# Attention heads of the first block handled one by one, or two at a time

**Profile.** How to read it: one execution, slowest core, us unless ns; L and a number is a source line. 1 busy time by engine, 2 the same in 40 slices (tenths; PEclk the granted TensorE clock), 3 DMA queues, 4 the chain that set the end, 5 groups by cost and what they waited for, 6 DMA issues and landing times.

```text
span 1675.7 us, 29602 instructions
## 1 busy us (share of the span) xinstructions
PE 1581.5 (94%) x11741; PEld 1492.5 (89%) x11741; DVE 1005.2 (60%) x1811; ACT 835.7 (50%) x1540; POOL 394.4 (24%) x392
## 2 busy tenths in 40 slices
PE   5799999999998999998989799999999999899999
PEld 5687888887887999997878699999999998699999
DVE  5666666676756755548543466655555555666653
ACT  4546655546646444434554454444444445564442
POOL 2442233441313211111111242111222120142200
PEclk9899999999999999999998899999999999899999
DMA  6333344433333555643233155555555554255564
GB/s 207 107 104 103 125 131 138 146 102 114 114 120 120 189 176 166 183 162 124 88 107 113 58 183 177 176 170 174 181 175 172 168 179 157 76 164 189 181 192 132
DMA packets 73946, 244.77 MB, mean 146 GB/s; under 512 B 9168, under 2 KB 12496, under 8 KB 73808
## 3 DMA queue, kind: packets, MB, share of 16 engines
q1 hardware_dynamic: 73808, 242.87, 45.1%
HBM read 241.79 MB, written 1.05 MB: 145 GB/s over the span
## 4 chain that ended last, share of the span: by engine, by line
PE 44%; DVE 3%; ACT 1%; issue 1%; DMA 1%; POOL 0%; SPq 0%; DVEq 0%; ACTq 0%
PE bank L1452 14%; PE bank L1453 14%; PE bank L1454 14%; PE bank L1599 1%; DVE w_lo L1763 1%; ACT prob L1705 1%; DMA ev_decay<-in_decay 1%; DVE prob L1754 0%; DVE od_run L2010 0%; PE bank L1535 0%; PE bank L1529 0%; PE bank L1483 0%; ACT w_hi L1611 0%; POOL whole L2045 0%; DVE prob L1890 0%
## 5 line engine op out<-in xcount | busy, mean ns | idle before, releaser
L1452 PE MATMUL bank<-xa_hi,w_hi 128*128 128x272 f32 (+1 forms) x2136 | 629.6, 295 | 17.3 <-DVE w_lo L1763 14.7
L1763 DVE TENSOR_TENSOR w_lo<-w_raw,w_hi 128x1024 fp32r<-128x1024 f32 (+2 forms) x472 | 576.7, 1227 | 72.4 <-ACT w_hi L1611 71.8
L1454 PE MATMUL bank<-xa_hi,w_lo 128*128 128x272 f32 (+1 forms) x2136 | 618.3, 289 | 0.0
L1453 PE MATMUL bank<-xa_lo,w_hi 128*128 128x272 f32 (+1 forms) x2136 | 618.2, 289 | 0.0
L1611 ACT ACTIVATE w_hi<-w_raw 128x1024 fp32r<-128x1024 f32 (+2 forms) x472 | 471.8, 1005 | 127.8 <-PE bank L1454 114.5
L1452 PEld LDWEIGHTS bank<-xa_hi,w_hi 128*128 128x128 f32 x2136 | 410.2, 192 | 30.7 <-DVE w_lo L1763 17.7
L1453 PEld LDWEIGHTS bank<-xa_lo,w_hi 128*128 128x128 f32 x2136 | 409.6, 192 | 0.6
L1454 PEld LDWEIGHTS bank<-xa_hi,w_lo 128*128 128x128 f32 x2136 | 409.7, 192 | 0.0
L1452 PE MATMUL bank<-ffn_hi,w_hi 128*128 128x272 f32 (+1 forms) x704 | 201.7, 287 | 0.0
L1453 PE MATMUL bank<-ffn_lo,w_hi 128*128 128x272 f32 (+1 forms) x704 | 201.3, 286 | 0.0
L1454 PE MATMUL bank<-ffn_hi,w_lo 128*128 128x272 f32 (+1 forms) x704 | 200.9, 285 | 0.0
(11 more groups left out here) (324 smaller groups left out, 2138.9 us busy)
## 6 DMA issues: line engine op xcount, KB each, us to landing
w_raw<-in_ffn_in SPq DMA_DIRECT2D x176, 512.0 KB, 3.9
w_raw<-in_ffn_out SPq DMA_DIRECT2D x64, 512.0 KB, 3.6
w_raw<-in_w_in SPq DMA_DIRECT2D x48, 512.0 KB, 3.7
w_raw<-in_ev_in SPq DMA_DIRECT2D x41, 512.0 KB, 3.7
w_raw<-in_ffn_out SPq DMA_DIRECT2D x32, 384.0 KB, 4.0
w_raw<-in_w_out SPq DMA_DIRECT2D x16, 512.0 KB, 3.7
w_raw<-in_od_in SPq DMA_DIRECT2D x10, 512.0 KB, 3.9
w_raw<-in_w_xk SPq DMA_DIRECT2D x8, 512.0 KB, 3.6
```

The costliest lines, as they stand in the source:

```text
L1452: eng.matmul(o, w_h, a_h, start=first, stop=False)
L1453: eng.matmul(o, w_h, a_l, start=False, stop=False)
L1454: return eng.matmul(o, w_l, a_h, start=False, stop=last)
L1763: eng.tensor_tensor(st.dst, st.src, st.hi.bitcast(F32), ALU.subtract).then_inc(S["lo"], 1)
```

**Starting point.**

- median of 3 runs: 1672.24 us (1671.88 to 1674.04)
- the profiled execution's own time: 1677.59 us
- its span: 1675.7 us
- mean granted TensorE clock: 0.966
- PE busy: 1581.5 us (94%)
- DVE busy: 1005.2 us (60%)
- ACT busy: 835.7 us (50%)
- POOL busy: 394.4 us (24%)

**Task.**

```python
SEQ = 256; DEPTH = 2; D_MODEL = 1024
MOBA_HEADS = 6; DIFF_HEADS = 4; SB_HEADS = 6

def diff_attention(q, k, v, lam, head_norm_g, lam_init):
        ...
        sc = jnp.einsum('bhqd,bhkd->bhqk', qi, k).astype(jnp.float32) * scale
        mask = kpos[None, :] <= (q0 + jnp.arange(Q_BLOCK))[:, None]
        p = jax.nn.softmax(jnp.where(mask, sc, -jnp.inf), axis=-1).reshape(b, h, 2, Q_BLOCK, s)
        a = p[:, :, 0] - lam * p[:, :, 1]
        return jnp.einsum('bhqk,bhkd->bhqd', a.astype(v.dtype), v)

def stick_breaking_attention(q, k, v):
        ...
        z = jnp.einsum('bhqd,bhkd->bhqk', qi, k).astype(jnp.float32) * scale
        mask = kpos[None, :] < (q0 + jnp.arange(Q_BLOCK))[:, None]
        log_beta = jax.nn.log_sigmoid(z)
        log_1m_beta = jnp.where(mask, log_beta - z, 0.0)
        between = lax.cumsum(log_1m_beta, axis=3, reverse=True) - log_1m_beta
        w = jnp.where(mask, jnp.exp(log_beta + between), 0.0)
        return jnp.einsum('bhqk,bhkd->bhqd', w.astype(v.dtype), v)

def hybrid_mixer(hn, ...):
    proj = hn @ w_in
    ...
    merged = jnp.concatenate([from_heads(a_o) * jax.nn.silu(mg),
                              from_heads(b_o).astype(hn.dtype) * jax.nn.silu(dg),
                              from_heads(c_o) * jax.nn.silu(sg)], axis=-1)
    return merged @ w_out
```

**Modification.** MoBA and stick-breaking units now take the two heads of a 128-partition tile, and both query blocks. A differential unit takes one head, its two softmaxes as the pair. MoBA and differential units are built from `head_scores`, `head_weigh`, `head_turn` and `head_mix`, which were there for other parts of the program: they emit the matmuls of the two members alternately, on different partitions of the input (scores) or of the output (values). The differential scores no longer wait between their matmuls. The stick-breaking steps handle two heads in turn on every engine, and their scratch goes from three buffers of three rows to four of two. The list of units of a layer gets shorter, from 29 before the merges to 13.

```diff
+PARTS1 = [(0, 0, P), (1, P, SEQ)]
...
-        def turn_and_mix(p, p_mark, nq, kblocks, values, v_marks, place, write):
...
-        def attend(q, k, qk_marks, nq, nk, kblocks, bias, bias_marks, scale, values, v_marks, place, write, sink=None):
...
-            stick = Ring([sb1(f"stick{i}", [P, 3, 384]) for i in range(3)])
+            stick = Ring([sb1(f"stick{i}", [P, 2, 384]) for i in range(4)])
...
-                def moba_unit(hd, qb, r_mqk=r_mqk, r_mv=r_mv, mixed_marks=mixed_marks):
-                    t, p0 = hd // 2, (hd % 2) * 64
-                    nk = P * (qb + 1)
-                    write = mix[p0:p0 + 64, t, qb * P:(qb + 1) * P], mixed_marks[t].append
-                    return attend(mq[p0:p0 + 64, t, qb * P:(qb + 1) * P], mk[p0:p0 + 64, t, 0:nk], r_mqk, P, nk,
-                                  QB[:qb + 1], const("causal", P * (1 - qb), nk), [], 64 ** -0.5,
-                                  [mv[:, j, hd * 64:(hd + 1) * 64] for j in range(qb + 1)], r_mv, (p0, 64), write)
-
-                def diff_unit(hd, qb, l=l, mixed_marks=mixed_marks, r_dqk=r_dqk, r_dv=r_dv):
-                    nk = P * (qb + 1)
+                def moba_unit(t, r_mqk=r_mqk, r_mv=r_mv, mixed_marks=mixed_marks):
+
+                    while not (probs.open(2) and psum.open(2) and stats.open(2)):
+                        yield True
+                    held = [probs.take() for _ in range(2)]
+                    heads = [([{"q": mq[p0:p0 + 64, t, qb * P:(qb + 1) * P], "k": mk[p0:p0 + 64, t, 0:nk], "c0": c0, "n": nk,
+                                "bias": const("causal", P * (1 - qb), nk), "bias_ready": []} for qb, c0, nk in PARTS1], p, pfree)
+                             for p0, (_, p, pfree) in zip((0, 64), held)]
+                    slots, st = head_scores(heads, P, 64 ** -0.5, r_mqk[2 * t:2 * t + 2])
+                    yield True
+                    weighed = head_weigh(slots, st)
+                    yield True
+                    while not (psum.open(2) and probs_t.open(2)):
+                        yield True
+                    turned = [head_turn(weighed[h], [(p, 0, P, 0), (p, P, P, P), (p, 2 * P, P, SEQ)], [(P, 0, 3 * P)])
+                              for h, (_, p, _) in enumerate(held)]
+                    for (pi, _, _), tu in zip(held, turned):
+                        probs.free[pi] = [tu[2].turned]
+                    yield True
+                    while not psum.open():
+                        yield True
+                    values = lambda j, h: mv[:, j, (2 * t + h) * 64:(2 * t + h) * 64 + 64]
+                    mx = head_mix([([(values(0, h), tu[1], P, 0, 0, SEQ), (values(1, h), tu[1], P, SEQ, P, P)], h * 64, 64)
+                                   for h, tu in enumerate(turned)], SEQ, [r_mv] + [tu[2].done for tu in turned], mix[:, t, :])
+                    for tu in turned:
+                        probs_t.free[tu[0]] = [mx.mixed]
+                    mixed_marks[t].append(mx.done)
+
+                def diff_unit(hd, l=l, mixed_marks=mixed_marks, r_dqk=r_dqk, r_dv=r_dv):
+
                     t = hd // 2
-                    while not (probs.open() and psum.open() and stats.open()):
+                    while not (probs.open(2) and psum.open(2) and stats.open(2)):
                         yield True
-                    b, o, free = psum.take()
-                    pi, p, pfree = probs.take()
-                    si, st_, sfree = stats.take()
-                    parts = [((2 * hd + c) % 4) * 32 for c in range(2)]
-                    st = add("diff", nk=nk, o=o, p=p, stat=st_, scale=32 ** -0.5, lam=lam_t[:, 4 * l + 2:4 * l + 3],
-                             pairs=[(dq[p0:p0 + 32, t, qb * P:(qb + 1) * P], dk[p0:p0 + 32, t, 0:nk]) for p0 in parts],
-                             bias=const("causal", P * (1 - qb), nk), ready=flat(r_dqk), free=flat(free), pfree=flat(pfree),
-                             sfree=flat(sfree), scored=[sig("scored") for _ in range(2)],
-                             top=[sig("row_max") for _ in range(2)], shift=sig("shift"),
-                             exp=[sig("exp") for _ in range(2)], inv=sig("inverse"), lam_ready=lam_ready,
-                             share=[sig("share") for _ in range(2)], done=sig("weighed"))
-                    psum.free[b] = [st.top[1]]
-                    stats.free[si] = [st.done]
+                    held = [probs.take() for _ in range(2)]
+                    heads = [([{"q": dq[p0:p0 + 32, t, qb * P:(qb + 1) * P], "k": dk[p0:p0 + 32, t, 0:nk], "c0": c0, "n": nk,
+                                "bias": const("causal", P * (1 - qb), nk), "bias_ready": []} for qb, c0, nk in PARTS1], p, pfree)
+                             for p0, (_, p, pfree) in zip((((2 * hd + c) % 4) * 32 for c in range(2)), held)]
+                    slots, st = head_scores(heads, P, 32 ** -0.5, r_dqk[2 * t:2 * t + 2])
                     yield True
+                    w = add("diff_weigh", p=st.p, stat=st.stat, lam=lam_t[:, 4 * l + 2:4 * l + 3], lam_ready=lam_ready, exp=st.exp,
+                            inv=[sig("inverse") for _ in range(2)], share=sig("share", 3), done=sig("weighed", 2))
+                    for slot in slots:
+                        stats.free[slot] = [w.done]
+                    probs.free[held[1][0]] = [w.done]
                     yield True
-                    write = (mix[(hd % 2) * 64:(hd % 2) * 64 + 64, MOBA_T + t, qb * P:(qb + 1) * P],
-                             mixed_marks[MOBA_T + t].append)
-                    for m in turn_and_mix(p, st.done, P, QB[:qb + 1], [dv[:, j, hd * 64:(hd + 1) * 64] for j in range(qb + 1)],
-                                          r_dv, ((hd % 2) * 64, 64), write):
-                        probs.free[pi] = [m] if m else None
+                    while not (psum.open() and probs_t.open()):
                         yield True
+                    p = held[0][1]
+                    s, pt, tu = head_turn([w.done], [(p, 0, P, 0), (p, P, P, P), (p, 2 * P, P, SEQ)], [(P, 0, 3 * P)])
+                    probs.free[held[0][0]] = [tu.turned]
+                    yield True
+                    while not psum.open():
+                        yield True
+                    values, p0 = [dv[:, j, hd * 64:(hd + 1) * 64] for j in range(2)], (hd % 2) * 64
+                    mx = head_mix([([(values[0], pt, P, 0, 0, SEQ), (values[1], pt, P, SEQ, P, P)], p0, 64)], SEQ,
+                                  [r_dv, tu.done], mix[p0:p0 + 64, MOBA_T + t, :])
+                    probs_t.free[s] = [mx.mixed]
+                    mixed_marks[MOBA_T + t].append(mx.done)
 
...
-                def stick_unit(hd, r_sqk=r_sqk, r_sv=r_sv, mixed_marks=mixed_marks):
-                    t, p0 = hd // 2, (hd % 2) * 64
-                    while not (stick.open() and psum.open()):
+                def stick_unit(t, r_sqk=r_sqk, r_sv=r_sv, mixed_marks=mixed_marks):
+
+                    while not (stick.open(2) and psum.open(2)):
                         yield True
-                    si, st_, sfree = stick.take()
-                    b, o, free = psum.take()
-                    a = add("stick", q=sq_[p0:p0 + 64, t, :], k=sk[p0:p0 + 64, t, :], o=o, st=st_, scale=64 ** -0.5,
-                            ready=flat(r_sqk), free=flat(free), sfree=flat(sfree), scored=sig("stick_scored"),
-                            mag=sig("stick_abs"), e=sig("stick_exp"), soft=sig("stick_soft"), low=sig("stick_low"),
-                            beta=sig("stick_beta"), rest=sig("stick_rest"), masked=sig("stick_masked"))
-                    psum.free[b] = [a.rest]
+                    held, banks = [stick.take() for _ in range(2)], [psum.take() for _ in range(2)]
+                    a = add("stick", pairs=[(sk[p0:p0 + 64, t, :], sq_[p0:p0 + 64, t, :]) for p0 in (0, 64)],
+                            o=[b[1] for b in banks], st=[h[1] for h in held], scale=64 ** -0.5, ready=flat(r_sqk[2 * t:2 * t + 2]),
+                            free=flat([b[2] for b in banks]), sfree=flat([h[2] for h in held]), scored=sig("stick_scored"),
+                            mag=[], e=[], soft=[], low=[], beta=[], rest=[], masked=[])
+                    for b in banks:
+                        for name, marks in (("abs", a.mag), ("exp", a.e), ("soft", a.soft), ("low", a.low), ("beta", a.beta),
+                                            ("rest", a.rest), ("masked", a.masked)):
+                            marks.append(sig("stick_" + name))
+                        psum.free[b[0]] = [a.rest[-1]]
                     yield True
                     yield True
-                    b2, o2, free2 = psum.take()
-                    c = add("stick_between", o=o2, st=st_, ready=a.masked, beta=a.beta, free=flat(free2),
-                            summed=sig("stick_summed"), logw=sig("stick_log"), w=sig("stick_w"), done=sig("stick_weights"))
-                    psum.free[b2] = [c.logw]
+                    while not psum.open(2):
+                        yield True
```

(161 more changed lines are left out.)

82 lines of the change are left out of this document (removed).

**Predicted.** TensorE was taken to bound the first block's weaves; per layer 7.8 (pairs), 6 (differential), 2 (starts) and 3 us (tail) made 19, 38 in both, less a third about 26: 1646 us, range 1632 to 1661.

**After the run.** New time over old: 0.9849, so faster.

| | before | after |
|---|---|---|
| median | 1673.14 us (1671.88 to 1677.64, 4 runs) | 1649.75 us (1648.39 to 1651.08, 4 runs) |
| ratio | | 0.9849, 95% interval 0.9823 to 0.9875 |
| profiled execution | 1677.59 us | 1648.42 us |
| its span | 1675.7 us | 1646.6 us |
| granted TensorE clock, mean | 0.966 | 0.970 |

The kernel is 23.4 us faster by the medians. The two spans differ by 29.1 us, but the profiled execution before was some 4 us above its median; up to the end of the first block, at 524.0 us before and 499.6 us after, the traces differ by some 24.5 us, and that is what is explained here.

A forecast was written before the change was run, and what follows sets the result against it.

The forecast's parts named there:

- The main cause: First block's two weaves: TensorE busy without a break, heads' products run side by side; time off TensorE comes off the end.
- The rival: Not in the prediction; from the experiments: shorter list and fewer, larger steps are the main gain; no chance given.
- The estimate for the pairs of MoBA and stick-breaking: Scores and values, three pairs each per layer: 768 columns fall from 1.3 to 0.65 us, 12 x 0.65 = 7.8 us.
- fewer starts: TensorE products in each layer: some ten fewer starts of 0.2 us give 2 us.
- the 6 us per layer of the forecast: Differential heads: two turns of 1.45 and about 1.0 us become one of about 0.95: 4 x 1.5 us.
- The tail: Last stick-breaking heads idle TensorE 2.8 us; with 13 units they finish under filler, saving 3 us per layer.
- took off a third: From 38 us in both layers to about 26, because VectorE and ScalarE will sometimes hold back the faster TensorE.
- The way to a slower time that the forecast named: Paired units' VectorE bursts delay each weight-tile split, TensorE stalls, its clock drops: 1685 us; chance of slower 0.04.

**Why the prediction was right.**

The forecast was 1646 us, 26 us off; measured were 1649.75 us, 23.4 us off (ratio 0.9849, 0.9823 to 0.9875). The mechanism was right. That the number came so close is partly luck: TensorE's saving on the heads was forecast at 31.6 us for both layers and was 41.4, and what would come back as waiting was put at 12 us and was 24.

**The main cause was read rightly: products of different heads run side by side on TensorE, and TensorE sets the pace of the weaves.** TensorE's time for the heads fell from 45 to 24 us in the first weave and from 45 to 25 us in the second (a weave is the stretch of a layer in which attention steps stand between weight tiles). Two runs show that the end follows. With a wait between the two heads in MoBA and stick-breaking scores and values, and the differential heads left as changed, the changed kernel took 1666.08 us; with each differential score product made to wait for the one before, it took 1667.98 us. Their ratios to the kernel before, measured beside each, are 0.9930 and 0.9933 against 0.9849: each is about 14 us slower than the changed kernel, with all steps, banks and units in place. The first is the cleaner one, since it puts these products back to 22.0 us in the first weave, where they took 20.6 before. The second costs more than the old waits did: 11.3 us against 9.3, and a granted clock of 0.79 and 0.57 about the first block of scores. So both parts count, but how the gain divides between them is open.

**The rival was the new schedule: 13 units instead of 29 before the merges, in fewer and larger steps.** It is not the cause. The kernel before, with its units admitted at the changed kernel's pace, took 1678.0 us against 1676.0 us (ratio 1.0004, 0.9991 to 1.0018). The changed kernel with its units admitted at the old pace took 1647.66 us (ratio 0.9828, 0.9800 to 0.9856), no different from the changed one; there the two weaves were 6 us shorter, but the two output projections, which waited for their input, 7.6 us longer. The first of these runs also shows that time taken off TensorE does not come off the end by itself: single heads now stood next to each other and overlapped, the heads took 12.6 us less in the first weave, and 10.8 us of idle time and 5.3 us more for weight tiles used it up.

**The estimate for the pairs of MoBA and stick-breaking was right.** It halved 1.3 us per pair, 7.8 us per layer, and put 2 us per layer on fewer starts. The trace shows 10.6 us in the first weave and 9.4 in the second for these four kinds, starts included: a pair fell from 1.7 to 0.8 us. Not in the forecast by name were the values of the differential heads, 1.7 us per layer, and the transposes, 1.2 us, which also became fewer and larger steps.

**The differential scores gave more than the 6 us per layer of the forecast: 7.3 us.** It supposed two products side by side, 0.95 us per head. The kernel emits both heads of a tile in one step, and their eight products, on four different groups of 32 partitions, took 1.06 us together, 0.5 us per head. In sequence at 0.22 us per 128 columns their 1536 columns would take 2.6 us, and two at a time 1.3 us before any start. So more than two ran at once. The Trainium skill says in "TensorEngine Tiling (Array Packing)", section "Overview", that with a small dimension of 32 or less the array works as four tiles, up to four times as fast. The trace agrees: 1.06 us is 2.5 times faster than the 2.6 us estimated for the sequence.

**The tail was about as forecast.** The wait of 2.8 us for the last stick-breaking weights is gone from each layer, where 3 us were put down. The change also brought the output projections 2.2 and 1.9 us, because they no longer begin at the lower clock; the forecast had not counted that.

**Of the 41.4 us that TensorE saved on the heads, 18.4 us came back as idle time, 44%; the forecast took off a third, the tail included.** Idle time rose by 9.7 and 8.7 us although the 2.8 us at the end of each layer had gone, so 24 us of waiting are new. (Nor was TensorE quite without a break before, as the forecast had it: it idled 12.8 and 7.6 us in the two weaves.) The forecast put this down to VectorE and ScalarE, and missed POOL. Of the first weave, the waits for POOL's rotated k rose from 2.5 us (with one for q) to 6.8 us: a paired unit is admitted so early that it stands ready when k is announced, and its scores come right behind the rotation's first matmul. The waits for the probabilities, 6.1 us and nearly all for differential heads, and those for weight tiles, 9.6 us against 6.1, are those of VectorE and ScalarE. With the scores moved one weight tile back the waits for k vanished and the kernel took 1642.44 us (ratio 0.9782, 0.9748 to 0.9816), about 11 us less by the ratios, although the waits for probabilities grew to 8.0 us. That shows the early scores to be a cost on the path. What the remaining waits would give was not tried.

**The way to a slower time that the forecast named** was that bursts on VectorE starve TensorE until its clock drops. It did not come in the changed kernel, whose granted clock was 1.00 from 80 to 200 us. With the single heads emitted at the same pace the clock did fall, but not by that way: weight matmuls took 0.41 instead of 0.28 us behind a wait for POOL's k and a block of differential scores that wait for each other, not behind waits for a weight split.

**What to carry to other kernels.**

Put products that use different partitions of the input or of the output next to each other in TensorE's stream, without a wait between them. Here products on different input partitions (scores) wrote to different banks, and products on different output partitions (values) shared one; nothing else was tried. Look for waits between products that do not depend on each other: in the kernel before, the second softmax of each differential head and query block waited for the first, whose result lay in the same bank. Waits of this kind, put back one per product, cost as much as holding all other heads apart, partly through the clock. When TensorE gets faster by this, ask at once which of its inputs were only just in time; here a delay of one step for the scores was worth 11 us beside the 25 us of the change itself, both by the ratios. And an experiment that reorders products has to be read in the trace before its time is believed, since here the reordered products still overlapped.

**What the runs showed of the hardware.**

Products emitted in the order A, A, B, B, where A and B are heads on different partitions, appear in the record as A, B, A, B, and take the same time as if emitted so: 2.4 us per weave for the stick-breaking values either way, against 5.1 us with a wait between A and B. The record does not tell whether the build or the engine moved them. The Trainium skill's page "TensorE: Matmul & The Clock Gate", section "Part 3: Packing small matmuls — row/col tiling", has matmuls on different parts of the array running at once, and the trace agrees. The same section says that matmuls start and end in program order; if the build did not move them, the rows of this run speak against that.

Waits between such small products cost in two ways. The same 16 instructions of differential scores took 1.06 us without waits and 5.63 us with one between each two products of a head, 3 us above the 2.6 us estimated for their columns in sequence. And the granted clock fell with them: it was 1.00 from 100 to 109 us of that run, 0.79 from 109 to 115 and 0.57 from 115 to 120, and the longest of the 16 took 0.79 us, against 0.38 us without waits. So part of the 3 us is the lower clock. Where a wait came only between two heads, with two products on either side, it cost little: the four kinds of MoBA and stick-breaking products took 22.0 us with 12 such waits, against 20.6 us for single heads without them.
